# First tile of a hybrid decoder layer turned and multiplied ahead of its norm, with whole transposes for the last keys and four more load rooms

**Profiler page.** One profiled execution on the slowest core, in us unless ns is written; L12 is line 12 of the kernel. 1 busy time (PEld: TensorE's weight loads), 2 busy tenths in 40 slices (PEclk: granted clock), 3 DMA queues, 4 the chain that ended last, 5 costly groups with the idle time before them and its releaser, 6 DMA issues.

```text
span 290.2 us, 4518 instructions; the slowest of 8 cores (286.7 to 290.2 us)
## 1 busy us (share of the span) xinstructions
PE 269.3 (93%) x1898; PEld 171.6 (59%) x1898; DVE 106.9 (37%) x165; ACT 74.6 (26%) x121; POOL 48.8 (17%) x49
## 2 busy tenths in 40 slices
PE   5589999999999999899998999999889999999972
PEld 1468883227777948383997487666455345454641
DVE  1695100500657797748737031545222001000002
ACT  4583110402323213404147011533110010000202
POOL 1000010000377768792000000000000000000000
PEclk9979999999999999999999999999999999999999
DMA  6999978999993749999992795899979999999961
GB/s 168 311 291 365 315 286 227 304 335 341 348 322 95 207 124 304 282 334 322 343 313 77 220 300 201 223 320 275 341 244 290 294 366 316 358 334 331 290 236 36
DMA packets 22417, 79.74 MB, mean 275 GB/s; under 512 B 2575, under 2 KB 2831, under 8 KB 22398
## 3 DMA queue, kind: packets, MB, share of 16 engines
q1 hardware_dynamic: 22398, 79.46, 85.7%
HBM read 79.19 MB, written 0.26 MB: 274 GB/s over the span
## 4 chain that ended last, share of the span: by engine, by line
PE 76%; DMA 10%; DVE 7%; ACT 3%; issue 2%; POOL 1%; SPq 1%
PE ps L1008 16%; PE ps L1047 16%; PE ps L1132 12%; PE ps L1087 11%; DMA ring<-weights 10%; PE ps L1067 5%; PE ps L1147 3%; PE ps L1071 3%; PE ps L1175 2%; DVE w_lo L727 2%; PE ps L1022 1%; PE ps L1160 1%; PE ps L1150 1%; PE ps L1100 1%; POOL products L486 1%
## 5 line engine op out<-in xcount | busy, mean ns | idle before, releaser
L486 POOL TENSOR_TENSOR products<-u,prm 128x496 f32<-128x496 f32 x28 | 43.8, 1600 | 50.2 <-DVE u L780 38.8
L1132 PE MATMUL ps<-hn_hi,w_hi 128*128 128x264 f32 x128 | 26.8, 290 | 0.0
L1132 PE MATMUL ps<-hn_lo,w_hi 128*128 128x264 f32 x128 | 26.1, 285 | 0.0
L1132 PE MATMUL ps<-hn_hi,w_lo 128*128 128x264 f32 x128 | 26.1, 285 | 0.0
L727 DVE TENSOR_TENSOR w_lo<-ring,w_hi 128x1024 fp32r<-128x1024 f32 x11 | 16.8, 1532 | 21.1 <-ACT w_hi L534 21.1
L797 DVE TENSOR_REDUCE cv<-products 128x16 f32<-128x496 f32 x28 | 18.0, 661 | 14.0 <-POOL products L486 14.0
L1008 PE MATMUL ps<-w_hi,hn_hi 128*128 128x512 f32 x48 | 20.4, 425 | 2.6 <-DVE hn_lo L721 2.6
L1087 PE MATMUL ps<-ring,f_own 128*64 128x256 f32 x152 | 20.6, 382 | 2.0 <-DMA ring<-weights 1.7
L1132 PEld LDWEIGHTS ps<-hn_hi,w_hi 128*128 128x128 f32 x128 | 19.8, 188 | 3.5 <-issue 3.5
L1047 PE MATMUL ps<-ring,cv 128*64 128x512 f32 x84 | 19.5, 594 | 0.7 <-DVE cv L826 0.7
L1132 PEld LDWEIGHTS ps<-hn_lo,w_hi 128*128 128x128 f32 x128 | 19.8, 188 | 0.0
(11 more groups left out here) (182 smaller groups left out, 387.5 us busy)
## 6 DMA issues: line engine op xcount, KB each, us to landing
ring<-weights SPq DMA_DIRECT2D x100, 512.0 KB, 12.5
raw_first<-weights SPq DMA_DIRECT2D x20, 512.0 KB, 9.2
raw_hn<-weights SPq DMA_DIRECT2D x16, 512.0 KB, 15.5
raw_split<-weights SPq DMA_DIRECT2D x8, 512.0 KB, 17.9
x_rows<-x_all SPq DMA_DIRECT2D x4, 512.0 KB, 9.7
x_rows<-x_own SPq DMA_DIRECT2D x1, 384.0 KB
cst<-consts SPq DMA_DIRECT2D x1, 383.0 KB, 7.4
x_late<-x_own SPq DMA_DIRECT2D x2, 128.0 KB, 4.9
```

The costliest lines, as they stand in the source:

```text
L486: nc.gpsimd.tensor_tensor(products[i % 2][:, :, :], windows, taps, ALU.mult).then_inc(conv_mult, 1)
L1132: last = mm(k_ps(p)[:, half], w, a[:, k, half], start=k == 0 and n == 0, stop=k == KT - 1 and n == 2)
```

**Timings so far.**

| what | value |
|---|---|
| time, median of 3 runs | 291.26 us (291.17 to 292.24) |
| the profiled execution | 292.27 us, span of its slowest core (core 4) 290.2 us |
| spans of the eight cores | 286.7 to 290.2 us |
| PE busy | 269.3 us (93%) |
| DVE, ACT, POOL busy | 106.9, 74.6, 48.8 us |
| DMA, mean | 275 GB/s, 79.74 MB |
| waits of PE for constants, for the first tile's low half, for the gain | 3.6, 2.6, 2.2 us |
| first value product of PE | 15.77 us |
| granted clock of TensorE, 16 to 42 us / 42 to 280 us | 0.93 / 1.00 of full speed |

**Computes.**

```python
# D_MODEL 1024, SEQ 512 + 16 meta tokens = 528, 16 heads of 64, CONV_WIDTH 31, D_FF 4096, all float32
hn = rms_norm(h_res, norm_mix_gain)            # y = x * rsqrt(mean(x^2) + eps) * gain
q, k, v = (hn @ w_l[:, part] for part in (Q, K, V))
fg = hn @ w_forget + b_forget
glu_in = hn @ w_glu + b_glu
gate_attn, gate_conv = sigmoid(hn @ w_ga), sigmoid(hn @ w_gc)
a = forgetting_attention(q, k, v, fg) @ w_attn_out    # logit[t,s] = q_t.k_s/8 + sum_{s<j<=t} log f_j, causal softmax
u = glu_in[..., :D] * sigmoid(glu_in[..., D:])
c = silu(layer_norm(causal_depthwise_conv(u), gain, bias)) @ w_conv_out + b_conv_out
h_res = h_res + (gate_attn * a + gate_conv * c) @ w_out
hn = rms_norm(h_res, norm_mlp_gain)
h_res = h_res + square(relu(hn @ w_up)) @ w_down
return rms_norm(h_res, final_norm_gain)[:, 16:]
```

**Patch.** Of the constants the identity is loaded by itself first, and piece 0 ahead of the second tile of x; the rest of the constants comes after piece 7. The first tile is transposed without its norm: the gain is applied by features after the transpose (the gain row is turned by eight one-column matmuls), and the inverse root of each row is applied later, to the first tile's values as they are copied, to the first 128 tokens of each pair's keys, and to the forget gate's first 128 tokens. Its squares are taken after those of the other tiles, and the inverse roots are spread over partitions by one matmul. The value products of the first two tiles are ordered by the arrival of their pieces. In attention the last 16 keys are turned by a fifth transpose of 128 columns from a padded tile of probabilities, one ACT copy takes all five, and the last values product has 128 partitions, of a tile that GpSimd clears and fills. Two steps of the attention's output projection come one pair sooner. Four rooms are added: two where keys 3, 4 and 5, 6 were, and two beside the MLP's operands.

```diff
@@ -141,7 +142,10 @@
 RING = 18
 FIRST_ROOMS = 2 * (FIRST_BUFS - SPLIT_BUFS)
 HN_ROOMS, SPLIT_ROOMS = 8, 2 * SPLIT_BUFS
-N_SLOTS = RING + FIRST_ROOMS + HN_ROOMS + SPLIT_ROOMS
+
+EARLY_KEYS, LATE_KEYS, VALUE_ROOMS = (3, 4), (5, 6), 2
+N_SLOTS = RING + FIRST_ROOMS + HN_ROOMS + SPLIT_ROOMS + 2 + VALUE_ROOMS
+AO_STEPS = (3, 5, 7)
 
 
 def _rooms():
...
@@ -149,7 +153,11 @@
     slot, former = [], []
     free = [(-1, i, None) for i in range(RING)]
     free += [(SPLITS[FIRST_BUFS - 1], i, "first") for i in range(RING, RING + FIRST_ROOMS)]
-    free += [(SPLITS[-1], i, "splits") for i in range(RING + FIRST_ROOMS, N_SLOTS)]
+    late = RING + FIRST_ROOMS + HN_ROOMS + SPLIT_ROOMS
+    free += [(SPLITS[-1], i, "splits") for i in range(RING + FIRST_ROOMS, late)]
+    free += [(PIECE_AT[("ao", 0), 0] - 0.5, late, "early keys")]
+    free += [(PIECE_AT[("ao", 1), 0] + 0.2, late + 2 + i, "values") for i in range(VALUE_ROOMS)]
+    free += [(PIECE_AT[("ao", 1), 0] + 0.5, late + 1, "late keys")]
     for s in range(N_PIECES):
         free.sort(key=lambda room: room[:2])
...
             return keys_early[:, p, :] if p < 5 else keys_rest[:, p - 5, :]
@@ -315,8 +334,10 @@
             return ps[:, b:b + 2, :].rearrange("p a b -> p (a b)")[:, AT:AT + T]
 
         s_ps, f_ps = two_banks(2), two_banks(F_BANK)
-        pt_ps = ps[:, PT_BANK, :]
+        pt_ps = ps[:, PT_BANK:PT_BANK + 2, :].rearrange("p a b -> p (a b)")[:, 0:T_PAD]
         o_ps = ps[:, OUT_BANK, 0:OWN]
+        gain_cols = ps[:, value_bank(0, 1), 0:KT]
+        first_x = v_rows[:, 0, 0:2, :].rearrange("p a (k n) -> p (a k) n", n=P)
...
@@ -409,6 +434,12 @@
                     sp.wait_ge(split_done, len(SPLITS))
                 elif former == "first":
                     sp.wait_ge(split_done, FIRST_BUFS)
+                elif former == "early keys":
+                    sp.wait_ge(scored, EARLY_KEYS[-1] + 1)
+                elif former == "late keys":
+                    sp.wait_ge(scored, LATE_KEYS[-1] + 1)
+                elif former == "values":
+                    sp.wait_ge(pv_done, FT)
                 elif former is not None:
                     if former in SPLIT:
...
@@ -420,10 +451,11 @@
                 sp.dma_start(x_rows[:, n, :], x_all[n * P:(n + 1) * P, :]).then_inc(x_in[n], 16)
 
             sp.dma_start(gain_row[:, :], gain_mix.unsqueeze(0)).then_inc(gain_in, 16)
+            sp.dma_start(ident, consts[:, C_ID:C_ID + P]).then_inc(ident_in, 16)
             load_x(0)
+            load(0)
             load_x(1)
-            sp.dma_start(cst[:, :], consts).then_inc(cst_in, 16)
-            for s in range(4):
+            for s in range(1, 4):
                 load(s)
             load_x(2)
             load_x(3)
@@ -431,6 +463,7 @@
             sp.dma_start(x_rows[96:X_ROWS, OWN_TILE, :], x_own[96:X_ROWS, :]).then_inc(x_in[OWN_TILE], 16)
             for s in range(4, 8):
                 load(s)
+            sp.dma_start(cst[:, P:], consts[:, P:]).then_inc(cst_in, 16)
             sp.dma_start(wf_raw[:, :, :], w_f).then_inc(wf_in, 16)
             sp.dma_start(bf, b_forget).then_inc(bf_in, 16)
...
@@ -485,7 +518,7 @@
                 windows, taps = conv_operands(i)
                 nc.gpsimd.tensor_tensor(products[i % 2][:, :, :], windows, taps, ALU.mult).then_inc(conv_mult, 1)
 
-            pool.wait_ge(gain_spread, 1)
+            pool.wait_ge(rs_spread, 1)
             nc.gpsimd.memset(mean_w[:, :], 1.0 / D).then_inc(zero_set, 1)
             clear_wf()
             pool.wait_ge(cst_in, 16)
@@ -496,6 +529,16 @@
             pool.wait_ge(u_ready, 2)
             for i in range(POOL_STEPS):
                 multiply_taps(i)
+            pool.wait_ge(conv_sum, CONV_STEPS)
+            nc.gpsimd.memset(probs_2[:, :, T:], 0.0).then_inc(padded, 1)
+
+            pool.wait_ge(small_turned, TURN["co"] + 1)
+            nc.gpsimd.memset(v_last[:, :, :], 0.0).then_inc(v_last_cleared, 1)
+            pool.wait_ge(v_last_cleared, 1)
+            pool.wait_ge(v_by_act, 6)
+            for c in range(FT):
+                nc.gpsimd.tensor_copy(v_last[strip(c), c::FT, :], v_tail[strip(c), :, :]).then_inc(v_last_set, 1)
+            pool.wait_ge(v_last_set, FT)
             for p in range(2, PAIRS):
                 select_heads(p)
...
@@ -511,11 +554,16 @@
             def root(n):
                 r = rows_of(n)
                 act.wait_ge(x_in[n], 32 if n == OWN_TILE else 16)
-                if n:
-                    act.wait_ge(x_squared, n)
+                if ROOT[n]:
+                    act.wait_ge(x_squared, ROOT[n])
                 A(junk[0:r, :], x_rows[0:r, n, :], ACT.Square, accum_out=ss[0:r, n:n + 1]).then_inc(x_squared, 1)
-                act.wait_ge(x_squared, n + 1)
+                act.wait_ge(x_squared, ROOT[n] + 1)
                 A(sd[0:r, n:n + 1], ss[0:r, n:n + 1], ACT.Sqrt, bias=eps_rms[0:r, :], scale=1.0 / D).then_inc(x_std, 1)
+
+            def high_first(j):
+                tiles = slice(j * FT, (j + 1) * FT)
+                act.wait_ge(first_gained, j + 1)
+                A(hn_hi[:, tiles, 0:P], first_x[:, tiles, :], ACT.Copy).then_inc(x_hi if j else first_hi, 1)
 
             def high_x(n):
...
@@ -537,7 +585,9 @@
 
                 for t in (0, 2):
                     act.wait_ge(v_done, (FULL - 1) * v + t + 1)
-                    A(v_rows[:, v, t, :], ps[:, value_bank(v, t), :], ACT.Copy).then_inc(v_by_act, 1)
+                    if t == v == 0:
+                        act.wait_ge(x_rstd, ROOT[0] + 1)
+                    A(v_rows[:, v, t, :], ps[:, value_bank(v, t), :], ACT.Copy, scale=1.0 if t else rstd[:, 0:1]).then_inc(v_by_act, 1)
                 act.wait_ge(plain_done, PLAIN_COUNT[PIECE_AT[("v", v), PER_CHUNK - 1]])
                 A(v_tail[:, v, :], ps[:, TAIL_BANK[v], 0:P], ACT.Copy).then_inc(v_by_act, 1)
...
@@ -578,11 +628,11 @@
                 act.wait_ge(p_turned, p + 1)
                 if p:
                     act.wait_ge(pv_done, p)
-                A(pt[:, 0:FULL, :].rearrange("p t n -> p (t n)"), pt_ps, ACT.Copy).then_inc(pt_main, 1)
+                A(pt[:, :, :].rearrange("p t n -> p (t n)"), pt_ps, ACT.Copy).then_inc(pt_copied, 1)
 
...
@@ -602,22 +652,29 @@
 
             act.wait_ge(const_set, 1)
             A(sd[:, 7:8], eps_rms, ACT.Sqrt)
-            root(0)
+            act.wait_ge(gain_turned, 1)
+            A(rs[:, 0, 0:KT], gain_cols, ACT.Copy).then_inc(gain_cols_kept, 1)
+            high_first(0)
+            high_w(0)
+            high_first(1)
             root(1)
-            high_w(0)
-            high_x(0)
             high_w(1)
+            high_w(2)
             high_x(1)
-            high_w(2)
             high_w(3)
+            act.wait_ge(gain_spread, 2)
+            A(gain_bc[:, :], gain_ps, ACT.Copy).then_inc(gain_kept, 1)
             root(2)
             root(3)
             high_x(2)
             root(OWN_TILE)
             high_x(3)
             high_x(OWN_TILE)
+            root(0)
             high_w(split_of(("v", 1), 0))
             copy_values(0)
+            act.wait_ge(rs_spread, 1)
+            A(rs[:, 0, :], ps[:, TAIL_BANK[1], 0:P], ACT.Copy).then_inc(rs_kept, 1)
             high_w(split_of(("v", 1), 1))
             act.wait_ge(wf_in, 16)
...
@@ -705,15 +762,46 @@
 
             def scale_x(n):
                 r = rows_of(n)
-                dve.wait_ge(x_std, n + 1)
+                dve.wait_ge(x_std, ROOT[n] + 1)
                 V.reciprocal(rstd[0:r, n:n + 1], sd[0:r, n:n + 1]).then_inc(x_rstd, 1)
-                dve.wait_ge(x_rstd, n + 1)
-                if n == 0:
-                    dve.wait_ge(gain_spread, 1)
-                elif n == 1:
+                dve.wait_ge(x_rstd, ROOT[n] + 1)
+                if n == 1:
+                    dve.wait_ge(gain_spread, 2)
+                elif n == 2:
                     dve.wait_ge(gain_kept, 1)
                 V.scalar_tensor_tensor(out=x_rows[0:r, n, :], in0=x_rows[0:r, n, :], scalar=rstd[0:r, n:n + 1],
-                                       in1=gain_bc[0:r, :] if n else gain_ps, op0=ALU.mult, op1=ALU.mult).then_inc(x_normed, 1)
+                                       in1=gain_bc[0:r, :] if n >= 2 else gain_ps, op0=ALU.mult, op1=ALU.mult).then_inc(x_normed, 1)
+
+            def gain_first(j):
+                tiles = slice(j * FT, (j + 1) * FT)
+                if j:
+                    dve.wait_ge(x_turned, 1)
+                else:
+                    dve.wait_ge(first_turned, 1)
+                    dve.wait_ge(gain_cols_kept, 1)
+                V.tensor_tensor(first_x[:, tiles, :], x_banks(0)[:, tiles, :], rs[:, 0, tiles].unsqueeze(2).broadcast_to([P, FT, P]),
+                                ALU.mult).then_inc(first_gained, 1)
+
+            def low_first(j):
+                tiles = slice(j * FT, (j + 1) * FT)
+                if j:
+                    dve.wait_ge(x_hi, 1)
+                else:
+                    dve.wait_ge(first_hi, 1)
```

(161 more changed lines are left out.)

**Outcome.** The edit cost 1.5% of the run time.

| | before | after |
|---|---|---|
| time, median | 291.22 us | 295.94 us (295.15 to 296.39) |
| ratio to before | | 1.0151, 95% interval 1.0120 to 1.0182 |
| spans of the eight cores | 286.7 to 290.2 us | 291.3 to 294.1 us |
| PE, DVE, ACT, POOL busy | 269.3, 106.9, 74.6, 48.8 us | 272.7, 104.6, 76.2, 52.5 us |

The change made the kernel 1.5% slower. In some executions of these kernels the cores of a die ran at a lower granted clock and 3 to 10% longer; times and ratios here are of the other executions alone. Kernel and comparison were measured together, and a ratio can differ from the quotient of the two medians by up to 0.2%. The two profiles are those of different cores (4 before, 1 after), and the cores of one run differ by 3 us, so stages are compared by the same core or by the mean of all where it matters.

What follows compares the result with a forecast made beforehand. TensorE was taken to set the end, almost never idle from 15.77 us, with transfers binding too at the tail. Start 4 us plus attention 1.9 made 5.9, cut to 5.5 for contention: 285.8 us, range 283.0 to 289.0.

Steps and rivals of the forecast that it cites:

- the start: Start of the kernel: first value product at 10 us instead of 15.77; gain 4 us, range 2 to 5.
- The strongest way to the other side: Last piece lands no earlier, as added VectorE and GpSimd work delays convolution or values' padding, and slow early products: 293 us.
- slow first products: At the start, products after an idle stretch are slow: 6 in 2.26 us, against 24 in 5.56.
- the attention: Eight attention pairs: 0.28 us saved a pair, 2.2 in all, less 0.3 for longer copies in the last two: 1.9 us.
- the rooms: End of the kernel: transfers lose 2.2 us in 210 to 222 us because rooms are taken; four more give these back.

**Why the prediction was wrong.**

**The main cause of the slowdown.** The change makes TensorE's halo products of the first glu step wait for a copy on ScalarE, of the first tile's inverse roots spread over partitions, since they write the PSUM bank that the copy reads. In ScalarE's program that copy stands behind the rounding of weight piece 20, and piece 20 lands only at 51.6 us. ScalarE had sat 14.6 us idle there in the kernel before too, harmlessly. TensorE now stood still for 6.9 us (5.6 to 8.4 over the cores), and its granted clock over 42 to 60 us was 0.81 where it had been 1.00 before; the products after the pause took 2.6 us more. With only the order on ScalarE changed, the copies ahead of the piece, the kernel took 286.95 us instead of 295.94, 0.9837 of before instead of 1.0151. With only a wait of this kind put into the kernel before, it took 301.45 us, 1.0321 of before. That is 3.1% and 3.2%, 9 to 10 us either way. The rest of the change was worth 1.6%, and the wait swallowed it.

Right after this pause TensorE ran at the lower of its two levels, 1.2 GHz instead of 2.4: the granted clock was 0.50 in 54 to 56 us and 1.00 again in 60 to 62, and 16 halo products took 3.64 us right after the pause and 1.85 once the clock was back. The Trainium skill, "TensorE: Matmul & The Clock Gate", Part 1, describes just this, a clock halved after idleness and restored after sustained work; this trace agrees, by these clocks and durations.

That ScalarE did not take the ready copy first is seen in its timeline: 13.15 us idle, then its instructions one after the other in the program's order. That the copy was ready is seen with the order changed: it then ran at 43.07 us. The same page of the Trainium skill, Part 1, on the array's architecture, calls ScalarE's queue strictly first in, first out, and the trace agrees.

**Where the prediction failed, first: the wait was not looked for.** It took the start's gain through to the end of the kernel, with the glu step as it had been, and put nothing for a new wait there. What the runs showed in its place is the wait of 6.9 us and the slow products behind it, 9.4 us when such a wait was put in alone. The diff had the line (a wait for the kept inverse roots ahead of the halo products), and the profile before had its price: ScalarE's idle time of 14.6 us before its instruction at 52.65 us, while TensorE reached the halo products at 47.97 us. The copy of the last values, two instructions behind, ended at 54.84 us; read together they give a wait of 54.84 - 47.97 = 6.9 us. The strongest way to the other side was sought in the convolution's chain, in the padding of the values and in slow early products, at 293 us; behind the glu step no new wait of TensorE is above 0.4 us.

**Second: the start, forecast 4 us.** The first product was forecast at 10 us and came at 12.5. Two terms were left out of the sum. One is what TensorE itself does ahead of the first tile's turn: eight one-column products for the gain, 3.57 us, and a first spread of the gain, about 1.9 us, so that the turn started only at 7.8 us. The other is the path behind the turn: ScalarE rounds piece 0, the first weight piece, only after the first half of the turned tile, at 10.2 us and without having to wait for the piece, and VectorE has its low half ready at 12.46 us. Moving the first spread behind the turn let the turn start earlier, at 6.7 us on core 4, but not the first product, which still came at 12.37 us there.

From the first product on, the forecast was close: it had 16.5 us up to the end of the fourth tile's turn (10 to 26.5), and core 1 took 16.8 (12.50 to 29.31). It had allowed for slow first products, and they came: six in 2.93 us on core 1, or 0.49 each, where 36 took about 8.4 soon after on most cores, or 0.23 each. The granted clock reads 1.00 in that stretch, so why they were slow is open. They are not always so: on core 1 of the kernel before, the first products, after 1.3 us of idle time, came 0.23 us apart from the second on.

The rest is the choice of the core. The fourth tile's turn was forecast at 26.5 us instead of 30.6 and ended at 28.5 instead of 29.5 in the mean of the cores. The value stage ended 0.3 us sooner in the mean (0.5 with the copies ahead), not 4. The forecast's rows came from core 4, whose value tail began at 42.44 us where the mean was 41.35. On that core alone the stage did gain 2 us.

**Third: the attention, forecast 1.9 us, was right in kind and too small.** A pair went from 3.27 to 2.90 us, 0.37 less instead of 0.28: five transposes took 0.70 us and the ten values products 0.73, where the sum had allowed 0.74 and 0.76. The attention's part alone, put into the kernel before, took it from 291.55 to 288.23 us, 3.3 us less by these medians and 3.8 by the ratio of 0.9869.

**Fourth: the rooms, forecast to give back about 2 us.** The gap in the transfers at 210 to 222 us (busy for 0.82 of it on core 4, 0.85 in the mean of the cores) was real, but it took no added room to close it: with the attention's part alone the share was 0.98. Taking the four rooms out of the kernel with the copies ahead cost 0.5 us, within the noise. The rooms were not tried without the attention's part. Which piece of the attention's part closed the gap, the shorter pairs or the output projection's earlier steps, which free their rooms sooner, was not separated.

With the copies ahead the whole change gave 0.9837, the attention's part alone 0.9869; that leaves 0.9 us for the start and the rooms together, and since the intervals overlap even this is not shown. Neither of the two was run alone.

**What to carry to other kernels.**

When a change hangs a new wait of the busiest engine on an instruction of another engine, read what stands ahead of that instruction in the other engine's program, and how long the engine idles there: idle time that cost nothing becomes the price of the wait. Place such a copy ahead of anything that waits for a transfer. And sum up an early start by what the busy engine itself has to do before it and by each engine's order on the way to the first product, over all cores rather than on the slowest.

**What the runs showed of the hardware.**

Small products were not cheap at the start. Eight products of one column each, with the gain row as one operand, took 3.57 us, 0.45 us each, where eight transposes of 128 columns in the same stretch took 1.97. And a pause cost more than its length: one wait, 7.0 us on the slowest core, cost the kernel 9.4 us, and the two groups of 16 products right after it took 2.6 us more than the same groups later (7.99 against 5.43).
